# One inference step of a two-layer recurrent trunk on eight cores: the engines' instruction lists and the PSUM turns are laid out again

### Which function is being tuned?

```python
def _trunk(h, segs, states, p):
    ...
    for layer in range(DEPTH):
        j = layer // 2
        if layer % 2 == 0:
            mixed, (a1, a2, a3, a4) = _even_mixer(h, segs, (ssd[j], ssd_conv[j], rg[j], rg_conv[j]), p, j)
            ...
        else:
            mixed, (a5, a6) = _odd_mixer(h, segs, (gla[j], hgrn[j]), p, j, layer)
            ...
        h = _layer_norm(ALPHA * h + mixed, p['ln1_g'][layer], p['ln1_b'][layer])
        h = _layer_norm(ALPHA * h + _sq_relu_mlp(h, p['mlp_w1'][layer], p['mlp_w2'][layer]),
                        p['ln2_g'][layer], p['ln2_b'][layer])
```

### Which lines change?

All five lists and the string of bank turns are replaced by others that hold the same words in another order, made by a plan in which transfers land later than in the plan of the lists before. No step, tile, buffer, ring or transfer size is touched. The core of the diff, with the start of each list (those of ScalarE and VectorE are left out and differ in the same manner):

```diff
 ORDER = {
     "pe": """
-cv.0 cv.1 cv.2 cv.3 dt.0 cv.4 s1.0.g0 z.0 dt2.0.t s2.0.e dt2.0.e cv.5 s1.0.g1 s2.1.e cb.0 s2.2.e bt.0 s1.1.g1 s1.1.g0 s1.0.x z.1 s2.0.u s3.0.y s1.1.x
-s3.0.i s2.1.u cb.1 cv.6 z.2 s1.2.g1 cv.7 s3.1.y bt.1 s3.1.i cv.8 z.3 s1.2.g0 s1.2.x s1.3.g1 s2.2.u s1.3.g0 s1.3.x s3.2.y s2.3.e s3.2.i cv.9 s1.4.g0
-s2.3.u s1.5.g0 cv.10 s3.3.i s1.4.g1 s3.3.y z.4 z.5 s1.4.x s2.4.e z.6 gn.0 s2.4.u s1.5.g1 s2.5.e s2.6.e s3.4.y s3.4.i s1.5.x s1.6.g1 cv.11 cv.12
...
+cv.0 cv.1 dt.0 cv.2 cv.3 cv.4 cv.5 bt.0 s1.0.g1 s2.0.e s1.0.g0 s2.1.e z.0 cb.0 s2.2.e dt2.0.t dt2.0.e s1.0.x z.1 s1.1.g1 s2.0.u s3.0.y s1.1.g0 s1.1.x
+s1.2.g1 s3.0.i s2.1.u cb.1 z.2 cv.6 s1.3.g1 cv.7 s3.1.y s3.1.i bt.1 cv.8 s1.2.x z.3 s1.2.g0 s2.2.u s1.3.g0 s3.2.y s1.3.x s2.3.e s3.2.i cv.9 s2.3.u
+s1.4.g0 s1.5.g0 cv.10 z.4 s3.3.i s3.3.y z.5 s1.4.x s1.4.g1 s2.4.u s3.4.y gn.0 s2.4.e s2.5.e s1.5.g1 z.6 s3.4.i s1.5.x cv.11 cv.12 s2.6.e s2.5.u
...
 """,
...
     "pool": """
-hx.0 dm.0 dm.1 df.0 ld.0 cv.0 cv.1.h cv.1.t1 cv.2.h lc.0 dm.2 cv.2.t1 cv.3.h cv.3.t1 cv.4.t1 dm.3 df.1 dm.4 dm.5 dm.6 ts.0.b cv.4.h cv.5.h cv.5.t1
-dm.7 lw.0 df.2 s3.0.a cv.6.h dm.8 cv.6.t1 s3.0.z dm.9 cv.7.h s3.1.a cv.7.t1 dm.10 s3.1.z cv.8.h s3.2.a s3.2.z cv.8.t1 cv.9.t1 df.3 cv.9.h cv.10.h
...
+dm.0 hx.0 dm.1 ld.0 cv.0 cv.1.h cv.1.t1 cv.2.h cv.2.t1 cv.3.h lc.0 dm.2 dm.3 dm.4 df.0 dm.5 cv.3.t1 ts.0.b cv.4.t1 dm.6 cv.4.h cv.5.h dm.7 dm.8 df.1
+df.2 s3.0.a cv.5.t1 cv.6.h s3.0.z cv.6.t1 cv.7.t1 dm.9 lw.0 cv.7.h cv.8.h s3.1.a s3.1.z s3.2.a s3.2.z cv.8.t1 cv.9.h dm.10 dm.11 df.3 cv.9.t1 s3.3.a
...
 """,
     "sp": """
-sm.0 sm.1 sm.2 sm.3 sm.4 sm.5 sm.6 sf.0 sf.1 sf.2 sf.3 sm.7 sm.8 sm.9 sm.10 sm.11 sm.12 sm.13 sm.14 sm.15 sm.16 sm.17 sm.18 sm.19 sm.20 sm.21 sm.22
-hl.0 wm.0 sm.23 sm.24 sm.25 wm.1 wm.2 wm.3 wm.4 hl.0 wm.5 wm.6 sf.4 wm.7 wm.8 sf.5 sf.6 sf.7 wm.9 wm.10 wm.11 sf.8 sf.9 sf.10 wm.12 sf.11 wm.13 wm.14
-sf.12 wm.15 sf.13 wm.16 wm.17 sf.14 sf.15 sf.16 sf.17 wm.18 sf.18 wm.19 sf.19 wm.20 wm.21 wm.22 wm.23 wm.24 sf.20 sf.21 wm.25 sf.22 wm.0 wm.1 wm.2
-wm.3 sf.23 sf.24 sf.25 sf.26 sf.27 sf.28 sf.29 wm.4 wm.5 wm.6 sf.30 wf.0 sf.31 wf.1 wf.2 wf.3 wf.4 wf.5 wm.7 wm.8 wf.6 wf.7 wf.8 wf.9 wf.10 wf.11
...
+sm.0 sm.1 sm.2 sm.3 sm.4 sm.5 sm.6 sm.7 sf.0 sm.8 sf.1 hl.0 sf.2 sf.3 sm.9 sm.10 sm.11 sm.12 sm.13 sm.14 sm.15 sm.16 sm.17 sm.18 hl.0 sm.19 sm.20
+sm.21 sm.22 wm.0 wm.1 sm.23 sm.24 wm.2 wm.3 sm.25 wm.4 wm.5 sf.4 sf.5 wm.6 wm.7 wm.8 sf.6 wm.9 wm.10 sf.7 sf.8 sf.9 sf.10 wm.11 wm.12 wm.13 wm.14
+wm.15 wm.16 wm.17 sf.11 sf.12 sf.13 sf.14 sf.15 sf.16 sf.17 sf.18 wm.18 wm.19 wm.20 wm.21 wm.22 wm.23 sf.19 sf.20 wm.24 wm.25 wm.0 sf.21 sf.22 wm.1
+wm.2 sf.23 wm.3 sf.24 wm.4 sf.25 wm.5 sf.26 sf.27 sf.28 wf.0 wm.6 sf.29 sf.30 wf.1 sf.31 wf.2 wf.3 wf.4 wm.7 wf.5 wm.8 wf.6 wf.7 wf.8 wf.9 wf.10 wm.9
...
 """,
 }
...
 BANKS = """
-0123456701 2435434160 4752061720 5476163402 7534072145 3016126307 5260701457 0472064124 6153624607 2041625746 0357412504 1534153714 0736251407 3651402613
...
+0123456701 3425601413 5027423570 2301546530 1736210453 2704612307 1620347650 1360417565 1072160473 1624731506 2713406317 3417413051 3764205137 6205134602
...
 """
```

More of the change, by code:

```diff
@@ new lines @@
+cv.12 s2.5.u z.6 s3.5.y p2.0 s3.5.i s1.6.x s1.7.g0 p2.1 s2.7.e s1.7.g1 s3.6.y s2.6.u p2.2 z.7 s3.6.i s1.7.x cv.13 cv.14 s2.7.u rg1.0.g0 rg1.1.g0
+rg1.0.g1 s3.7.i s3.7.y rg1.0.r0 p2.3 rg1.0.i0 cv.15 rg1.0.r1 cv.16 cv.17 rg1.1.i0 gn.1 rg1.1.r0 cv.18 rg1.0.i1 p2.4 p2.5 rg1.1.i1 rg1.1.r1 p2.6
+rg1.2.g0 rg1.2.r1 rg1.3.g0 cv.19 rg1.2.r0 rg1.2.i1 p1.16 rg1.1.g1 rg1.2.g1 rg1.2.i0 p2.7 rg1.3.g1 rg1.3.r1 rg1.3.r0 rg1.3.i0 p1.17 p1.18 rg1.3.i1
+p1.19 p1.20 p1.21 p1.22 dt.0 op.0 op.1 p1.23 lsm.0 op.2 op.3 op.4 p1.24 p1.25 p1.26 op.5 lsm.1.s dt2.0.t lsm.2 p1.27 cv.0 cv.1 op.6 p1.28 cv.2 s2.0.e
@@ new lines @@
+p1.13 cv.9 s2.4.u p1.14 s1.5.g0 p1.15 s1.6.g1 s1.6.g0 s3.4.i cv.10 s3.4.y z.3 z.4 p2.0 s1.5.x gn.0 p2.1 s1.7.g0 cv.11 s2.5.e s3.5.y s2.6.e s2.5.u
+s1.7.g1 cv.12 cv.13 p2.2 p2.3 s2.7.e s3.5.i p2.4 p2.5 s1.6.x p2.6 s2.6.u s3.6.y z.5 z.6 s3.6.i s1.7.x z.7 s2.7.u p1.16 rg1.0.g0 s3.7.y p1.17 p1.18
+rg1.0.g1 s3.7.i rg1.0.r0 p2.7 rg1.0.i0 p1.19 cv.14 cv.15 rg1.0.i1 p1.20 rg1.0.r1 p1.21 gn.1 p1.22 rg1.1.g0 cv.16 p1.23 p1.24 rg1.1.i0 rg1.1.r1
+rg1.1.r0 cv.17 rg1.1.g1 rg1.2.g0 rg1.1.i1 rg1.2.i0 rg1.2.r0 cv.18 p1.25 cv.19 p1.26 p1.27 p1.28 p1.29 p1.30 p1.31 rg1.3.g0 rg1.2.r1 rg1.2.g1 rg1.3.g1
@@ new lines @@
+c2.0.s c0b.0.g1 lsm.7.s c0b.1.v0 c0b.1.v1 c2.1.s c0b.1.g0 c2.1.k c0a.2.q c3.0.u0 c3.0.u c0b.1.g1 c0a.2.k c3.1.u0 c3.1.u c4.0.o0 c4.0.o c0b.2.v0
+c0b.2.v1 c0a.3.q c5.0 c0b.3.v1 c0b.3.v0 p1.0 p1.1 p1.2 c4.1.o0 c4.1.o p1.3 p1.4 p1.5 p1.6 p1.7 c5.1 p1.8 p1.9 p1.10 p1.11 c2.2.s p1.12 p1.13 p1.14
+p1.15 c2.2.k c0a.3.k c3.2.u0 c3.2.u c0a.4.k c0b.2.g0 c4.2.o0 c4.2.o c2.3.k c0b.2.g1 c2.3.s c0b.3.g0 c5.2 c3.3.u0 p2.0 c3.3.u c0b.4.v0 c0b.3.g1 p2.1
+c4.3.o0 c4.3.o c0a.5.k c2.4.k c5.3 c0b.5.v0 p2.2 p2.3 c0a.4.q c0a.5.q c3.4 c0b.4.g0 p2.4 c0b.5.g0 c2.4.s c0a.6.k c4.4 c0a.7.k c2.5.k c2.5.s c0a.6.q
@@ new lines @@
+lsf.7.s op.3 op.4 lsm.0 lsm.1.s lsm.2 op.5 su.15.a lsm.1.x op.6 op.7 lsm.3.s lsm.4 lsm.5.s lsm.3.x lsm.5.x su.15.b su.15.c su.15.d lsm.6 lsm.7.s
+lsm.7.x p1.0 p1.1 p1.2 p1.3 p1.4 p1.5 p1.6 p1.7 p1.8 p1.9 p1.10 p1.11 p1.12 p1.13 p1.14 p1.15 p2.0 p2.1 p2.2 p2.3 p2.4 p2.5 p2.6 p2.7 p1.16 p1.17
+p1.18 p1.19 p1.20 p1.21 p1.22 p1.23 p1.24 p1.25 p1.26 p1.27 p1.28 p1.29 p1.30 p1.31 p2.8 p2.9 p2.10 p2.11 lsf.1.x lsf.3.x lsf.0 lsf.1.s p2.12 lsf.2
+p2.13 p2.14 p2.15 lsf.3.s lsf.4 lsf.5.s lsf.6 lsf.5.x lsf.7.x lsf.7.s
@@ new lines @@
+p1.22 p1.21.s p1.23.r p1.24 p1.23.s lsm.1 p1.25.r p1.25.s p1.26 lsm.2 lsm.3 cv.0 p1.27.r lsm.4 p1.27.s cv.1 sl.0 p1.28 cv.2 s2.0.eb s2.0.b0 sl.1
+p1.29.r sl.2 p1.30 s1.0.d1 cv.3 dt2.0.t p1.29.s cv.4 p1.31.r sl.3 cb.0 p1.31.s sl.4 s1.0.d0 lsm.5 lsm.6 cv.5 bt.0 lsm.7 lnAm.0.t sl.5 lsf.0 cb.1
+dt2.0.e s1.1.d0 s1.1.d1 s2.0.b lsf.1 s2.1.b0 lnAm.0.e bt.1 s2.1.eb cv.6 lsf.2 s1.2.d1 s2.1.b lsf.3 cv.7 sl.6 lnBm.0 lsf.4 s1.2.d0 s2.2.eb lnBm.1
+lnBm.2 lnBm.3 lnBm.4 lsf.5 s1.3.d0 lnBm.5 lnBm.6 lnBm.7 s2.2.b0 lsf.6 p1.0 sl.7 cv.8 p1.1.r lsf.7 p1.2 s2.2.b p1.1.s p1.3.r lnAf.0.t s1.3.d1 p1.4
@@ new lines @@
+rg1.0.w p1.18 p1.19.r cv.17 p1.17.s p1.20 p1.21.r rg1.1.q0 rg1.1.l1 p1.19.s cv.18 p1.22 rg1.1.w p1.21.s p1.23.r rg1.1.l0 p1.23.s cv.19 rg1.1.w0
+rg1.2.r0 rg1.2.e0 p1.24 p1.25.r p1.26 p1.25.s rg1.2.r1 p1.27.r rg1.2.q1 p1.27.s rg1.2.i1 rg1.2.e1 p1.28 p1.29.r rg1.2.i0 rg1.2.l1 p1.30 p1.29.s
+p1.31.r p1.31.s rg1.2.q0 lsf.0 rg1.2.w rg1.3.r1 rg1.3.r0 rg1.2.l0 rg1.3.q1 rg1.3.i0 rg1.3.i1 rg1.3.q0 rg1.3.l0 lsf.1 rg1.3.e0 rg1.3.e1 rg1.3.l1
+rg1.2.w0 rg1.3.w rg1.3.w0 lsf.2 lsf.3 lsf.4 dt.0.d dt.0.te lsf.5 lsf.6 lsf.7 s2.0.b0 lnAf.0.t lnAf.0.e lsm.0 lsm.1 lnBf.0 lnBf.1 lnBf.2 lsm.2 cv.0
@@ new lines @@
+c3.0.b2 c0a.1.k lnAf.0.t c3.0.b c0b.0.t1 c1.2.e2 c0a.1.q lsm.7 lnAf.0.e c1.2.e1 c0a.2.k c2.1 c0b.1.t1 lnBf.0 c0b.1.t0 lnBf.1 c1.2.l c0b.1.v c0b.1.v0
+lnAm.0.t c4.0.q0 c4.0.q c1.3.e2 lnBf.2 lnAm.0.e c0a.2.q c3.1.b0 c3.1.b1 c3.1.b2 c5.0 c0b.2.v0 lnBf.3 c3.1.b c0b.2.v c2.2 c1.3.e1 lnBf.4 c1.3.l
+c0b.2.t0 c4.1.q0 c3.2.b0 c0a.3.q c3.2.b1 c3.2.b2 c3.2.b c4.1.q c0a.3.k lnBm.0 c0b.2.t1 c5.1 lnBm.1 c0b.3.t0 c0a.4.s c0b.3.t1 c0a.4.l c2.3 c4.2.q
+c4.2.q0 lnBm.2 lnBm.3 lnBm.4 c3.3.b0 c0b.3.v0 lnBm.5 c1.4.e2 c5.2 c0b.3.v c1.4.e1 lnBm.6 lnBm.7 c0a.4.t c0a.5.s p1.0 c0b.4.t0 c0a.5.l c1.4.l p1.1.r
@@ new lines @@
+lsf.7 lnAf.0.t lnAf.0.e c1.0.l c3.0.b0 lsm.0 c1.0.e1 c1.0.e2 lsm.1 c0a.2.e lsm.2 c0a.2.l lnBf.0 lnBf.1 lnBf.2 c0a.0.k lnBf.3 lsm.3 lsm.4 c0a.0.q
+lnBf.4 lnBf.5 lnBf.6 c1.1.l lsm.5 c1.1.e1 c1.1.e2 c0a.1.k lsm.6 lnBf.7 c0b.0.v0 lnAm.0.t c0b.0.v c0a.3.e c1.2.e2 c0a.1.q c0a.3.l c1.2.e1 lsm.7
+c0b.0.t0 c0b.0.t1 c2.0 lnAm.0.e c0b.1.v c0b.1.v0 c0b.1.t0 lnBm.0 c2.1 lnBm.1 c3.0.b1 c0a.2.q c3.0.b2 c0b.1.t1 c3.0.b lnBm.2 lnBm.3 c1.2.l c4.0.q
+c0b.2.v0 c3.1.b0 c4.0.q0 lnBm.4 c3.1.b1 c3.1.b2 c0a.3.q c0b.2.v lnBm.5 lnBm.6 lnBm.7 c3.1.b c5.0 p1.0 c0a.2.k c0b.3.v0 c3.2.b0 c1.3.l c0b.3.v c4.1.q0
@@ new lines @@
+c4.1.q c1.3.e2 p1.1.r c1.3.e1 p1.2 p1.3.r p1.4 p1.5.r p1.6 c5.1 p1.7.r p1.8 p1.9.r p1.10 p1.11.r p1.12 p1.13.r p1.14 p1.15.r c2.2 c0a.3.k c3.2.b1
+c3.2.b2 c3.2.b c4.2.q c0b.2.t0 c0a.4.s c4.2.q0 c2.3 c0b.3.t0 c0a.4.l c0b.2.t1 c3.3.b0 c5.2 c3.3.b1 c1.4.l c1.4.e1 c1.4.e2 c3.3.b2 c3.3.b c4.3.q0
+c4.3.q c0b.4.v c0b.3.t1 c3.4.b0 c0a.5.s c2.4 c5.3 c0a.5.l c0b.5.v c1.5.e2 c0a.4.t c0b.4.t0 c3.4.b1 c3.4.b2 c3.4.b c0a.5.t c1.5.l c1.5.e1 c0b.5.t0
+c0a.6.s c4.4 c0a.6.l c2.5 c1.6.l c5.4 c1.6.e2 c1.6.e1 p1.16 c0a.6.t c3.5.b0 c0a.7.s c0a.7.l p1.17.r c3.5.b1 c3.5.b2 c3.5.b c2.6 c1.7.l c4.5 c1.7.e1
@@ new lines @@
+c1.7.e2 c0a.8.s c5.5 c0a.8.l c0b.6.v c2.7 c3.6.b0 p1.18 c3.6.b1 c3.6.b2 c1.8.e2 c3.6.b c0b.6.t0 p1.19.r p1.20 p1.21.r c4.6 c3.7.b0 p1.22 c1.8.l
+p1.23.r p1.24 p1.25.r p1.26 c5.6 c0a.7.t c0a.8.t p1.27.r p1.28 c0b.7.v p1.29.r p1.30 c0b.7.t0 c1.8.e1 c0b.8.v c0b.8.t0 c2.8 c3.7.b1 c3.7.b2 c3.7.b
+p1.31.r c0a.9.s c0a.9.t c0a.9.l c4.7 c1.9.l c3.8.b0 c1.9.e2 c1.9.e1 c5.7 c3.8.b1 c3.8.b2 c3.8.b c2.9 c0a.10.t c0b.9.v c0a.10.s c0a.11.t c3.9.b0
```

(29 more changed lines are left out.)

670 lines of the change are left out of this document (302 added, 368 removed), and 26 rows, old and new, of the table BANKS.

### What did one profiled run look like?

How to read it: one execution, slowest core, us unless ns; L and a number is a source line. 1 busy time by engine, 2 the same in 40 slices (tenths; PEclk the granted TensorE clock), 3 DMA queues, 4 the chain that set the end, 5 groups by cost and what they waited for, 6 DMA issues and landing times.

```text
span 2599.9 us, 51201 instructions; the slowest of 8 cores (2570.8 to 2600.1 us)
## 1 busy us (share of the span) xinstructions
PE 2321.9 (89%) x14844; PEld 1233.3 (47%) x14844; DVE 1814.8 (70%) x3323; ACT 1602.7 (62%) x2913; POOL 807.2 (31%) x1010
## 2 busy tenths in 40 slices
...
GB/s 163 184 144 179 137 192 188 199 214 180 174 240 169 212 196 228 243 243 270 190 153 244 250 140 138 140 144 163 143 152 136 191 140 128 162 280 287 303 274 236
DMA packets 123421, 503.78 MB, mean 194 GB/s; under 512 B 13824, under 2 KB 14352, under 8 KB 113936
## 3 DMA queue, kind: packets, MB, share of 16 engines
...
q0 software_dynamic: 21344, 80.48, 21.7%
...
## 4 chain that ended last, share of the span: by engine, by line
PE 53%; DVE 16%; DMA 13%; issue 9%; ACT 5%; POOL 3%; DVEq 1%; SPq 0%; ACTq 0%; POOLq 0%
PE bank L1199 53%; DMA wf_s<-wbf 6%; DVE xc L1970 4%; DVE h L1970 2%; DMA wm_s<-wbf 1%; DMA hbx_s<-hin 1%; DVE xc L1967 1%; ACT L1544 1%; DMA gh_s<-Sng 1%; DVE h L1962 1%; DMA hbx_s<-hsp 1%; DVE Sx L1970 1%; DMA wm_s<-wts 1%; DMA Sng<-st_gh 1%; DVEq L715 1%
## 5 line engine op out<-in xcount | busy, mean ns | idle before, releaser
L1199 PE MATMUL bank<-hbx_s,wm_s 128*128 128x512 bf16 (+1 forms) x3040 | 625.7, 355 | 38.3 <-DMA wm_s<-wts 24.7
L1199 PE MATMUL bank<-hbm_s,wf_s 128*128 128x512 bf16 (+1 forms) x2560 | 519.8, 357 | 41.7 <-DMA wf_s<-wbf 18.6
L1199 PE MATMUL bank<-hid_s,wf_s 128*128 128x512 bf16 (+1 forms) x2560 | 502.8, 352 | 17.9 <-DMA wf_s<-wbf 11.4
L1199 PEld LDWEIGHTS bank<-hbx_s,wm_s 128*128 128x128 bf16 x3040 | 280.0, 100 | 315.3 <-issue 62.0
L1544 ACT ACT_TABLE_LOAD x266 | 341.3, 1283 | 68.8 <-PE bank L1199 33.3
L1199 PEld LDWEIGHTS bank<-hbm_s,wf_s 128*128 128x128 bf16 x2560 | 235.7, 101 | 277.7 <-issue 65.7
L1199 PEld LDWEIGHTS bank<-hid_s,wf_s 128*128 128x128 bf16 x2560 | 232.3, 99 | 257.0 <-issue 35.6
L1199 PE MATMUL bank<-yT_s,wm_s 128*128 128x512 bf16 (+1 forms) x1280 | 253.5, 358 | 29.4 <-POOL yT_s L2383 23.8
L1546 ACT ACTIVATE rl<-bank 128x512 f32<-128x512 f32 (+1 forms) x320 | 165.8, 533 | 180.9 <-PE bank L1199 168.9
L1962 DVE TENSOR_TENSOR hid_s<-bank,rl 128x512 bf16<-128x512 f32 (+1 forms) x256 | 147.4, 591 | 143.0 <-ACT rl L1546 139.8
L1970 DVE SCALAR_TENSOR_TENSOR xc<-u,pcol_s,xc 128x512 f32<-128x512 f32 (+2 forms) x288 | 190.5, 661 | 31.6 <-DVE xc L1970 1.4
...
## 6 DMA issues: line engine op xcount, KB each, us to landing
wf_s<-wbf SPq DMA_DIRECT2D x288, 512.0 KB, 6.2
wm_s<-wbf SPq DMA_DIRECT2D x284, 512.0 KB, 6.2
wbf<-wts POOLq DMA_DIRECT2D x68, 512.0 KB, 16.2
wf_s<-wts POOLq DMA_DIRECT2D x32, 512.0 KB, 11.8
wbf<-wf_s SPq DMA_DIRECT2D x32, 512.0 KB, 11.5
wm_s<-wts POOLq DMA_DIRECT2D x26, 512.0 KB, 10.3
wbf<-wm_s SPq DMA_DIRECT2D x26, 512.0 KB, 9.2
h<-hin SPq DMA_DIRECT2D x4, 2048.0 KB, 12.3
```

Of the source, the lines that this page charges most:

```text
L1199: return e.matmul(out, lhsT=lhsT, rhs=rhs, start=start, stop=stop)
```

### How long did it take before?

| | |
|---|---|
| median of 3 runs | 2603.9 us (2600.14 to 2610.43) |
| the profiled execution | 2602.5 us |
| its span on the slowest core | 2599.9 us |
| TensorE busy, matmuls | 2321.9 us (89%) x14844 |
| VectorE busy | 1814.8 us (70%) |
| ScalarE busy | 1602.7 us (62%) |
| GpSimd busy | 807.2 us (31%) |
| mean granted TensorE clock, both dies | 0.957 |
| chain that ended last | TensorE 53%, VectorE 16%, DMA 13%, issue 9%, ScalarE 5% |

### What did the forecast say?

The prediction took TensorE, busy for 2322 of 2600 us, as the bound, so only idle time could move. Its terms, 2603.9 - 22 - 5 + 8 - 8 = 2577, were shaded to 2584 us, range 2552 to 2617.

### Faster or slower?

Run time went up by 3.5%.

The changed kernel took 2699.35 us (median of 4 runs, the lowest 2693.36), the kernel before 2607.16 us beside it. The ratio is 1.0347, 95% interval [1.0305, 1.0388]: some 90 us were lost where about 20 were forecast as a gain. The ratios, and the times given for the experiments, leave out runs in which one die had a lower clock; in this comparison that was one of the changed kernel's four (2882.71 us).

The account below looks back on a forecast made before the run.

Parts of the forecast that it names:

- Later landing times put more work between a load and its use: Waits for wf and wm pieces out of wbf, 46.7 us in 49 waits, should about halve: minus 22 us.
- Transfers that now start together and land later: Over the transfers: those that now start together land later, plus 8 us in the sum.
- At the start 5 us go: At the start, first mixer piece asked for ahead of hbx: perhaps 5 us of the 17.2 us wait go.
- The middle gives nothing: Middle of the run: no gain, as TensorE is busy there for 252 to 256 us of 260.
- The other 190 us of waits move by a tenth: TensorE's small waits for other engines, 190 us: 19 us taken as spread, 8 us as likely gain from better placing.
- The matmul time stays near 2322 us unless the clock moves: TensorE's matmuls: no instruction added or removed, so their time stays near 2322 us unless the granted clock moves.
- The way to the slow side: Moved work waits for inputs on VectorE and ScalarE: plus 36 us, 2640 us; slower by over 0.5% had chance 0.20.

### Why was the prediction wrong?

The change replaced the order of every engine's list and of the PSUM banks by one planned with later landing times of transfers. 2584 us were forecast, 2699.35 us were measured, 3.47% over the kernel before.

**The main causes** are two, of about the same size. The first, which the forecast had wrong, is that the new order crowds copies that nobody waits for into a place where TensorE needs weights at once. Half of the loss is made in one stretch of 330 us, where passes 2 and 3 join. There (passes counted from 0) the new list of GpSimd issues 17 casts of layer 1's weights from DRAM to DRAM within 100 us instead of 7, while activations are loaded and stored, 5 MB in three transfers, in both kernels. The MLP's weight loads, which TensorE needs at once, then landed after 19.0 us instead of 9.2 us (medians), one of them after 50 us, and TensorE waited 36.6 us for them from 650 to 860 us instead of 2.7. With the new order in that stretch alone the kernel was 1.80% slower than before; with the same order but the casts of the stretch at their old places it was 0.4 to 0.5% slower, so the casts' places there make about 35 us of the loss (1.80 less 0.45 points of 2622 us; each figure rests on two runs, and by the median cores of die 0 it is 30 us). Part of the loss is slower matmuls: over this place (554 to 885 us, against 552 to 833 us before) the granted clock was 0.89 instead of 0.96.

With the casts cut to 1/32 of their bytes in both kernels, 39 of some 90 us are left between the two, or 53 of 85 us by the median core of one die, so over the whole run that traffic makes 32 to 51 us of the loss.

**The second cause** is the order itself. With the old order in that stretch alone the changed kernel was 1.78% over the kernel before, some 47 us. Most of it is lost where pass 4, the short one, begins: there that kernel's core 2 fell from 18 to 66 us behind. Counted by the weight loads that TensorE has issued since the start (14844 in all), the place lies between 4250 and 5250; the changed kernel lost 41 us there on core 2: TensorE's waits for the other engines grew from 21.4 to 52.2 us and those for transfers only from 2.9 to 6.4. With the casts' traffic cut to 1/32 in both kernels 38 us are still lost there, and only 12 of the 50 us at the first place. The order behind the last norm sum of pass 2, new by itself, cost 0.6%.

**Later landing times put more work between a load and its use; the waits for weights out of wbf, the bfloat16 copy in DRAM, halve, minus 22 us.** This is the step that failed. They went from 46.7 us to 84.2 us on the same core (2), and were 89.8 us (73.4 + 16.4) on the slowest, core 6. What the forecast took for a property of each load is one of the queue: the plan's landing times were made later, but the landing depends on what else is in flight, and the same plan moved the casts about: 68 pieces, each 512 KB of bfloat16 made from twice as many bytes of float32. Casts 35 to 42 come 8 to 16 other words earlier in GpSimd's list, which puts them into the join. The forecast read that list for its first loads only and has no term for where the casts stand in it, though the page before gave their count, 68, and 16.2 us to landing.

**Transfers that now start together and land later, plus 8 us.** This is the term that was mis-sized. The forecast did have transfers in each other's way, but at 8 us, a size with no source, set off by as much for better placement. At the first place alone the waits for transfers grew by 34 us (19.9 to 53.5), and the casts' new places in that stretch made 30 to 35 us of the run's time.

**At the start 5 us go, as the first piece is asked for ahead of hbx, the activations.** The wait for the pieces fell by more, on core 2 from 21.7 us (17.2 the longest) to 7.5 us, and turned into a wait of 17.0 us for hbx, which was now behind it: 24.5 us in all. At 500 weight loads both kernels stood at 139 us: nothing gained, for the two share the transfer engines, as the forecast itself said.

**The middle gives nothing.** Right: in the two stretches of 260 us from 1560 to 2080 us TensorE is busy for 252.59 and 255.64 us, against 252.39 and 255.88 before. Core 2 was 82 us behind at 8000 weight loads (1537 us of the run before) and 85 us at the end.

**The other 190 us of waits move by a tenth, with 8 us of likely gain.** They grew by 23 to 28 us, to 217.8 us (354.7 - 136.9). The forecast took the idle time, 278 us, from core 3 and the transfer waits, 88.6 us, from core 2; with core 3's own 83.1 us the other waits were 195 us. Two single waits of the new order show how: 10.4 us for GpSimd's sum before a norm and 7.3 us for ScalarE's copy of the time steps, at the join into the 144-token pass. Both stand there unchanged when the casts' traffic is cut to 1/32, so the casts do not cause them. That tiles are small in that pass, and TensorE has little work to put between the steps of the other engines, is an argument for why it is this pass; no run shows it, as none moved a single word.

**The matmul time stays near 2322 us unless the clock moves.** It moved: 2341.4 us busy on the slowest core, with the mean granted clock down from 0.953 to 0.961 on the eight cores to 0.937 to 0.944. These 19.5 us are paid on top of the waits. Around the long waits, on core 2 (columns as before: TensorE busy first, then its weight loads, VectorE, ScalarE, GpSimd, clock, transfer engines, GB/s):

```profile
750.00:760.00 10.00, 3.88 (x10) 1.51 (x12) 2.61 (x4) 2.71 (x5) 5.88 (x6) 0.51 0.99 129
780.00:790.00 10.00, 0.00 (x0) 0.00 (x0) 0.00 (x0) 0.00 (x0) 0.08 (x1) 0.52 1.00 170
```

The granted clock there is near the lower of its two levels, 1.2 of 2.4 GHz, in stretches in which TensorE is mostly or wholly idle, at transfer engines that are full.

**The way to the slow side** was named as compute steps waiting for their own inputs on VectorE and ScalarE, 36 us more, 2640 us. Taking the casts' traffic out of both kernels left 1.5 points between them, about 39 us, close to those 36 us, or 53 us by the median core of die 1. So that rival was real, and named its mechanism rightly: at the join into the 144-token pass TensorE's waits for the other engines grew by 31 us. But it was about half of what came: transfers held up by transfers stood in no rival, and the range ended at 2617 us.

**What stays open.** Putting all casts of the changed kernel back gave 24 us, less than the 35 us they make in the one stretch: the old places may not fit the new order elsewhere, but its interval is wide, and which of them then hurt was not tried. The share of the order outside the stretch was measured (1.78 points) and cut once (0.6 behind the last norm sum of pass 2), not taken apart further. At the join into pass 4 the order before that cut and the order behind it cost 26 and 19 us on core 2, each new by itself; which words do it is open.
